# Feed-forward products by blocks of two by two: seven block products for eight, with the gated values sent through memory

## The chip, the cores and the metric

The kernel runs on one core of a Trainium2 chip. The metric is the device time of one launch in microseconds; three runs are shown, and their median is the time before. TensorE (PE) multiplies, VectorE (DVE), ScalarE (ACT) and GpSimd (POOL) do the elementwise work, SyncE (SP) issues transfers. One execution was recorded by the profiler; the rows below come from it.

## The reference, cut to what matters

The reference is one layer of a hybrid decoder trunk for 1024 prompt tokens and 8 samples, in float32: a combined input projection, sparse attention and a gated MLP mixer, a merge, a feed-forward block and a last gated embedding. The change lies in the feed-forward block:

```python
x = x + rms_norm(merge @ w_out, ln_mix_post)
h = rms_norm(x, ln_ffn_pre)                               # 1032 tokens x 1024
f = (silu(h @ w_ffn_gate) * (h @ w_ffn_up)) @ w_ffn_down  # 1024 -> 2816 -> 1024
x = x + rms_norm(f, ln_ffn_post)
```

## The kernel before

Features lie on the 128 partitions, the N = 1032 tokens along the free axis; a tensor of 1024 features is DC = 8 chunks of 128 x 1032. Every product is done in a three-pass form: each operand is split into an upper half (rounded to the matmul's fp32r type) and a lower half (the rest), and `split_tile` (line 579) adds upper x upper, upper x lower and lower x upper, for each chunk and for three column groups of NW = 344 tokens, into one of two accumulators in PSUM. A tile of 128 output features and 8 chunks is thus 72 matmuls.

`split_weights` (line 592) is GpSimd's: a cast of the 128 x 1024 weight tile W into WS (L595), then the subtraction that gives the lower half (L597). SP fetches each tile into one of two slots of W.

`ffn` (line 2219) goes through the 22 hidden tiles of 128 features in four parts (6, 6, 5, 5). In a part it does a gate tile and an up tile for each hidden tile; VectorE multiplies the gate tile by the norm R1 (L2409), ScalarE applies Silu (L2368), VectorE multiplies by R1 again (L2411) and by the up tile (L2416), and the result is split into AH (ScalarE, L2370) and AL (VectorE, L2418), which stay in SBUF. Then come eight down tiles with the part's 6 or 5 chunks; from the second part on VectorE adds them to F (L2428). ScalarE and VectorE collect squares of the last part's result for the next norm (`SquareSum`, L371 and L377).

The first tile is special. The mixer's norm is spread over the partitions by TensorE (`row_spread`, L540); chunk by chunk VectorE scales the mixer's result MX (L2394), adds it to x in MT (L2397) and splits the sum (L514 on ScalarE, L519 on VectorE); TensorE does that chunk's share of the first gate tile, and then the 18 one-column matmuls of `row_sums` (L532) on the chunk's squares from ScalarE (L2359), of which the second norm comes. x is kept in memory meanwhile (`kept`) and fetched back into X in the last part. The stage `ple` behind it begins with a barrier of all engines.

Each engine works strictly in the written order and waits on semaphores (`wait_ge`); SP and ACT issue their transfers in the same order.

## Time and profile before

| | us |
|---|---|
| median of 3 runs | 2164.44 |
| lowest and highest run | 2157.68, 2168.77 |
| span of the profiled execution | 2161.2 |
| TensorE busy | 2027.2 (94%) |
| VectorE busy | 768.8 (36%) |
| ScalarE busy | 547.0 (25%) |
| GpSimd busy | 624.2 (29%) |

The profiled execution's own time is given as its span, from the first to the last instruction. Busy shares are means over stages with different limits, so the stretches and the order of time below are read for the feed-forward stage alone (1189 to 1989 us of the span). A matmul's duration in a row covers its whole way through the array; the time that it costs in a stream is the distance to the start of the next one.

### The profile page before, as it was taken

To read this page: it belongs to the slowest core of one execution; us is meant where nothing else is said; L and a number is where in the kernel's file an instruction comes from. 1 tells how busy PE (TensorE), PEld (TensorE's weight loads), DVE (VectorE), ACT (ScalarE), POOL (GpSimd) and SP (SyncE) were. 2 spreads that over 40 slices of the span, in tenths; PEclk is the share of its full clock that TensorE was granted. 3 is DMA by queue.
4 is the path that set the end of the run, shared out by engine and by line. 5 is a ranking of instruction groups with operands and counts; after the bars stand their busy time and mean duration, and the time that the engine had idled before them with its cause. 6 is when DMAs were issued, how large, how long until landed. Compare 5 with 4: busy or idle time off the path is not lost. (4 is left out here: it accounts for less than half of the span.)

```text
span 2161.2 us, 33839 instructions
## 1 busy us (share of the span) xinstructions
PE 2027.2 (94%) x14020; PEld 1947.7 (90%) x14020; DVE 768.8 (36%) x1442; ACT 547.0 (25%) x997; POOL 624.2 (29%) x506
## 2 busy tenths in 40 slices
PE   7999989876899989999989899999999999998997
PEld 6999989853788879999989799999999999998797
DVE  4104443233778863122231522103211321332723
ACT  5121044322577771010021311110000000011423
POOL 2323200001445553323332222233333323321230
PEclk9999989977899999999999799999999999999998
DMA  6233365225100011111112311111112111114011
GB/s 239 60 98 113 93 237 212 105 109 209 47 2 2 2 55 41 48 44 45 39 49 98 118 40 46 44 56 42 41 44 59 43 36 58 49 31 151 29 35 79
DMA packets 160346, 159.35 MB, mean 74 GB/s; under 512 B 19768, under 2 KB 150402, under 8 KB 157346
## 3 DMA queue, kind: packets, MB, share of 16 engines
q1 hardware_dynamic: 157394, 119.85, 17.8%
q0 software_dynamic: 2304, 33.56, 4.0%
q10 hardware_dynamic: 528, 4.23, 0.5%
q8 instruction: 89, 1.46, 0.3%
q14 instruction: 31, 0.25, 0.0%
HBM read 136.50 MB, written 25.31 MB: 75 GB/s over the span
## 5 line engine op out<-in xcount | busy, mean ns | idle before, releaser
L587 PE MATMUL ffn_acc<-HH,WS 128*128 128x344 f32 x2112 | 395.7, 322 | 8.7 <-DVE HL L519 7.5
L595 POOL CAST WS<-W 128x1024 fp32r<-128x1024 f32 (+2 forms) x125 | 132.2, 1058 | 873.8 <-PE ffn_acc L587 539.6
L587 PEld LDWEIGHTS ffn_acc<-HH,WS 128*128 128x128 f32 x2112 | 345.0, 189 | 9.0 <-issue 7.6
L597 POOL TENSOR_TENSOR WS<-W,WS 128x1024 fp32r<-128x1024 f32 (+2 forms) x125 | 302.7, 2422 | 10.0
L587 PE MATMUL ffn_acc<-HL,WS 128*128 128x344 f32 x1056 | 225.3, 322 | 0.0
L587 PE MATMUL ffn_acc<-AH,WS 128*128 128x344 f32 x1056 | 195.4, 320 | 0.0
L587 PEld LDWEIGHTS ffn_acc<-HL,WS 128*128 128x128 f32 x1056 | 179.8, 190 | 0.0
L587 PE MATMUL proj_acc<-HH,WS 128*128 128x344 f32 x912 | 174.6, 324 | 5.2 <-DVE HL L519 5.2
L587 PEld LDWEIGHTS ffn_acc<-AH,WS 128*128 128x128 f32 x1056 | 171.7, 188 | 0.0
L587 PEld LDWEIGHTS proj_acc<-HH,WS 128*128 128x128 f32 x912 | 149.4, 190 | 5.9 <-issue 4.2
L587 PE MATMUL merge_acc<-HH,WS 128*128 128x344 f32 x768 | 146.9, 324 | 6.6 <-DVE HL L519 6.6
L587 PEld LDWEIGHTS merge_acc<-HH,WS 128*128 128x128 f32 x768 | 127.0, 191 | 7.0 <-issue 5.4
L587 PE MATMUL ffn_acc<-AL,WS 128*128 128x344 f32 x528 | 111.6, 319 | 0.0
L1898 POOL TENSOR_SCALAR Hr<-Hr,tiny,gtok 128x128 f32<-128x128 f32 (+7 forms) x129 | 84.7, 666 | 93.1 <-DVE tiny L1978 63.1
L2368 ACT ACTIVATE E<-E 128x1032 f32<-128x1032 f32 x22 | 23.5, 1067 | 334.9 <-DVE E L2409 334.9
L2409 DVE TENSOR_TENSOR E<-ffn_acc,R 128x1032 f32<-128x1032 f32 x22 | 27.1, 1232 | 221.8 <-PE ffn_acc L587 216.2
L587 PE MATMUL proj_acc<-HL,WS 128*128 128x344 f32 x456 | 97.2, 322 | 0.0
L587 PEld LDWEIGHTS ffn_acc<-AL,WS 128*128 128x128 f32 x528 | 88.5, 188 | 0.0
L587 PE MATMUL merge_acc<-HL,WS 128*128 128x344 f32 x384 | 82.3, 323 | 0.0
L2370 ACT ACTIVATE AH<-E 128x1032 f32 x22 | 23.5, 1068 | 227.9 <-DVE E L2416 227.9
L2416 DVE TENSOR_TENSOR E<-E,ffn_acc 128x1032 f32<-128x1032 f32 x22 | 27.0, 1229 | 151.2 <-PE ffn_acc L587 151.2
L2119 ACT ACTIVATE E<-E 128x1032 f32<-128x1032 f32 x16 | 17.1, 1066 | 243.6 <-DVE E L2137 243.6
(425 smaller groups left out, 3726.3 us busy)
## 6 DMA issues: line engine op xcount, KB each, us to landing
W<-in_w_in SPq DMA_DIRECT2D x30, 512.0 KB, 3.9
W<-in_w_ffn_gate SPq DMA_DIRECT2D x22, 512.0 KB, 3.9
W<-in_w_ffn_up SPq DMA_DIRECT2D x22, 512.0 KB, 3.8
W<-in_w_ffn_down SPq DMA_DIRECT2D x16, 384.0 KB, 3.2
W<-in_w_ffn_down SPq DMA_DIRECT2D x16, 320.0 KB, 2.9
kept_x<-Z SPq DMA_DIRECT2D x1, 4128.0 KB, 13.4
Z<-kept_x SPq DMA_DIRECT2D x1, 4128.0 KB, 14.9
kept_x<-Z ACTq DMA_DIRECT2D x1, 4128.0 KB, 11.9
```

The costliest lines, as they stand in the source:

```text
L587: last = k.nc.tensor.matmul(acc[:, s, n, 0:NW], k.WS[:, ws, part, c, :], src[:, c, n * NW:(n + 1) * NW], start=(c == 0 and part == 0 and s ...
L595: k.nc.gpsimd.tensor_copy(k.WS[:, ws, 0, 0:nk, :], w).then_inc(hi_done, 1)
L597: k.nc.gpsimd.tensor_tensor(k.WS[:, ws, 1, 0:nk, :], w, k.WS[:, ws, 0, 0:nk, :].bitcast(F32), ALU.subtract).then_inc(split_done, 1)
L1898: nc.gpsimd.tensor_scalar(x, x, li[s % 2][:, j:j + 1], k.gtok[:, t, 3 * h + r:3 * h + r + 1], ALU.mult, ALU.mult).then_inc(p_ready, 1)
L2119: nc.scalar.activation(SA[:, u % 2, :], SA[:, u % 2, :], ACT.Sigmoid).then_inc(sig, 1)
L2368: nc.scalar.activation(SL, SL, ACT.Silu).then_inc(silu_done, 1)
L2370: nc.scalar.activation(one(k.AH, m), tokens(GU), ACT.Copy).then_inc(a_hi, 1)
L2409: nc.vector.tensor_tensor(tokens(SL), acc[:, 0, :, 0:NW], tokens(k.R1[:]), ALU.mult).then_inc(scaled, 1)
L2416: nc.vector.tensor_tensor(tokens(GU), tokens(SL), acc[:, 1, :, 0:NW], ALU.mult).then_inc(gated, 1)
```

## The change

The feed-forward products go by blocks of two by two. For a hidden tile (a "unit", 22 of them) the weights are A11 and A12 (gate, input features 0 to 511 and 512 to 1023) and A21 and A22 (up); the activations are B11 and B12 (features 0 to 511, tokens 0 to 515 and 516 to 1031) and B21 and B22. Instead of eight block products there are seven, on sums of blocks: S1 = A21 + A22, S2 = S1 - A11, S3 = A11 - A21, S4 = A12 - S2, and T1 = B12 - B11, T2 = B22 - T1, T3 = B22 - B12, T4 = B21 - T2. Each product keeps the three passes and is 4 chunks x 3 passes x 2 halves of 258 tokens. The 16 down units (4 parts of 3, 3, 3 and 2 pairs of hidden chunks, 4 pairs of output tiles each) go the same way.

- GpSimd does the four sums and seven lower halves of each unit's weights, all of them operations with two inputs on 128 x 512 (384, 256 in the down parts); ScalarE makes the seven upper halves, into a ring of four slots (RING), each behind the product that used the slot last. SP fetches quarters of 128 x 512.
- Each product has two PSUM banks (BANK); banks 0, 2 and 4 serve two products of a unit. ScalarE copies two of the products to SBUF, VectorE joins the seven (`take` with one operand in PSUM, `join` and, from the second down part, `add` with both in SBUF).
- The gated values of a unit are stored to memory (`hidden`) by a transfer that ScalarE issues in the next unit, and are read back for each down part; there the operands are built anew (`early` on GpSimd, `late` and `prepare` on VectorE, `prepare` on ScalarE) while the last unit before the part runs.
- At the start the mix runs in 16 half chunks, the residual sum goes to GpSimd, and the operands are scaled by R1, which is limited to 1 in the stage before, inverted after it and multiplied by the second norm.
- X is fetched back behind product 1 of the last unit.

```diff
+RING = (0, 1, 2, 3, 0, 1, 2)
+BANK = (0, 2, 4, 6, 0, 2, 4)
...
+def block_product(k, acc, j, n, ready=None, first=0):
+    b, op = BANK[j], operand(k, j, n)
+    for c in range(n):
...
+        for part, low in ((0, 0), (0, 1), (1, 0)):
+            for h in range(2):
+                last = k.nc.tensor.matmul(acc[:, b + h, 0:QN], k.WR[:, RING[j], part, c, :], op[:, low, c, h * QN:(h + 1) * QN],
...
         def _(sp):
...
+            sp.wait_ge(product, 7 * LAST + 2)
             sp.dma_start(k.X[:].rearrange("p c t -> p (c t)"), k.kept).then_inc(x_back, 16)
...
         def _(pool):
+            def low(u, j, n):
+                a = (A11, A12, A21, A11, A12, None, A22)[j]
+                src = k.S3[:, 0:n, :] if a is None else k.WQ[:, a, 0:n, :]
+                pool.wait_ge(w_hi, 7 * u + (j + 1))
+                nc.gpsimd.tensor_tensor(k.WR[:, RING[j], 1, 0:n, :], src, k.WR[:, RING[j], 0, 0:n, :].bitcast(F32),
+                                        ALU.subtract).then_inc(w_lo, 1)
...
+            def unit(u, n):
+                low(u, 0, n)
+                sum3(u, n)
+                low(u, 1, n)
+                sum1(u, n)
+                sum2(u, n)
+                low(u, 2, n)
+                sum4(u, n)
+                for j in range(3, 7):
+                    low(u, j, n)
...
+            for i in range(DC):
+                residual(i)
+            sum1(0, 4)
+            sum2(0, 4)
+            low(0, 2, 4)
+            for i in range(DC, 2 * DC):
+                residual(i)
+            sum4(0, 4)
...
+            early(0)
+            unit(FT - 1, 4)
...
         def _(pe):
+            def unit(u, n, new=None):
+                for j in range(7):
+                    if j < 3:
+                        pe.wait_ge(taken, 5 * u - 2 + j)
+                    elif j == 3:
+                        pe.wait_ge(taken, 5 * u - 3)
+                    elif j == 5:
+                        pe.wait_ge(taken, 5 * u + 1)
+                    else:
+                        pe.wait_ge(copied, 2 * u + (1 if j == 4 else 2))
+                    if new is not None:
+                        pe.wait_ge(built, new + j + 1)
+                    product_of(u, j, n)
...
         def _(act):
+            def unit(u, n, n1, silu=False, storing=False, new=None, tile=None, last=False):
...
+                copy(u, 0, p1)
+                high(u, 4, n)
+                if storing:
+                    store(u)
...
+                act.wait_ge(product, 7 * u + 2)
+                high(u, 5, n)
...
+                copy(u, 2, p5)
+                high(u, 6, n)
...
+                act.wait_ge(product, 7 * u + 5)
+                if not last:
+                    high(u + 1, 0, n1)
...
+                if silu:
+                    act.wait_ge(equal, u + 1)
+                    nc.scalar.activation(SL, SL, ACT.Silu).then_inc(silu_done, 1)
+                act.wait_ge(product, 7 * u + 6)
+                if not last:
+                    high(u + 1, 1, n1)
...
+                    act.wait_ge(product, 7 * u + 7)
+                    high(u + 1, 2, n1)
+                    high(u + 1, 3, n1)
...
+            high(0, 4, 4)
+            for c in range(DC):
+                act.wait_ge(x_new, DC + c + 1)
...
                 nc.scalar.activation(k.sq[:, c % 2, :], k.MT[:, c, :], ACT.Square).then_inc(squared2, 1)
...
         def _(dve):
+            def take(out, a, b):
+                nc.vector.tensor_tensor(two(out), two(a), b, ALU.add).then_inc(taken, 1)
+            def join(out, a, b):
+                nc.vector.tensor_tensor(out, a, b, ALU.add).then_inc(joined, 1)
+            def prepare(p, j):
...
+                dve.wait_ge(b_hi, 28 + 7 * p + j + 1)
+                nc.vector.tensor_tensor(to[:, 1], src, to[:, 0].bitcast(F32), ALU.subtract).then_inc(built, 1)
...
+            def gate_unit(u, first=False, new=None):
+                if new is not None:
+                    prepare(new, 0)
...
+                take(SL[:, 0:HN], p1, slot[1])
+                if new is not None:
+                    late(new, 0)
+                    prepare(new, 1)
+                    prepare(new, 2)
+                    late(new, 1)
...
+                take(u2, p1, slot[3])
+                if new is not None:
+                    prepare(new, 3)
...
+                join(SL[:, HN:N], u2, p5)
...
+                take(SL[:, HN:N], SL[:, HN:N], slot[4])
...
+                nc.vector.tensor_tensor(SL, SL, k.R1[:], ALU.mult).then_inc(equal, 1)
+                if new is not None:
+                    prepare(new, 4)
...
+                take(u3, u2, slot[5])
...
+                nc.vector.tensor_tensor(SL, SL, k.R1[:], ALU.mult).then_inc(rescaled, 1)
...
+                join(GU[:, HN:N], u3, p5)
...
+                take(GU[:, 0:HN], u3, slot[6])
...
+                nc.vector.tensor_tensor(GU, SL, GU, ALU.mult).then_inc(gated, 1)
+                if new is not None:
+                    prepare(new, 5)
+                    prepare(new, 6)
```

A down unit on VectorE has the same order, with the result's chunks in F in place of SL and GU, without the products with R1, with up to four `add` and in the last part the sums of squares.

## Rows read from the trace of the kernel before

**Rows 1.** Stretches: from:to, length, busy us (instructions) of PE, PEld, DVE, ACT, POOL, PE clock, DMA share, GB/s
```profile
1189.00:1246.00 57.00, 46.12 (x275) 45.05 (x275) 31.86 (x33) 19.87 (x21) 10.98 (x6) 0.73 0.34 121
1246.00:1984.10 738.10, 738.10 (x4680) 738.00 (x4680) 181.28 (x119) 70.31 (x65) 220.83 (x146) 1.00 0.16 49
```

**Rows 2.** Groups by line, stage matmuls: shapes, count, busy us, mean ns, idle before
```profile
L587 PE MATMUL ffn_acc<-HH,WS 128*128 128x344 f32 x2112 | 395.7, 322 | 8.7 <-DVE HL L519 7.5 <-ACT R L2363 1.1
L587 PE MATMUL ffn_acc<-HL,WS 128*128 128x344 f32 x1056 | 225.3, 322 | 0.0
L587 PE MATMUL ffn_acc<-AH,WS 128*128 128x344 f32 x1056 | 195.4, 320 | 0.0
L587 PE MATMUL ffn_acc<-AL,WS 128*128 128x344 f32 x528 | 111.6, 319 | 0.0
```

**Rows 3.** Order of time (start, length, engine, line): 254-column matmuls of the compression
```profile
331.51 0.28 PE L1058 MATMUL cmp_pre<-HH,HL 128*128 128x254 f32 x1
...
334.92 0.28 PE L1059 MATMUL cmp_pre<-HL 128*128 128x254 f32 x1
```

**Rows 4.** Groups by line and shape, GpSimd's two-input operation
```profile
L2097 POOL TENSOR_TENSOR WB<-W,WB 128x512 fp32r<-128x512 f32 x15 | 19.3, 1290 | 1.2
L597 POOL TENSOR_TENSOR WS<-W,WS 128x768 fp32r<-128x768 f32 x16 | 29.6, 1852 | 1.3
```

**Rows 5.** Groups by line and shape: VectorE, ScalarE
```profile
L2428 DVE TENSOR_TENSOR Z<-Z,ffn_acc 128x1032 f32 x24 | 29.5, 1229 | 124.7 <-PE ffn_acc L587 124.7
L2411 DVE TENSOR_TENSOR E<-E,R 128x1032 f32<-128x1032 f32 x22 | 46.2, 2102 | 24.9 <-ACT E L2368 24.9
L377 DVE TENSOR_TENSOR E<-E 128x1032 f32<-128x1032 f32 x8 | 9.9, 1233 | 11.8 <-ACT E L371 11.8
L563 DVE RECIPROCAL tiny<-tiny 128x9 f32<-128x9 f32 x3 | 0.6, 216 | 0.1
L2370 ACT ACTIVATE AH<-E 128x1032 f32 x22 | 23.5, 1068 | 227.9 <-DVE E L2416 227.9
L1872 ACT ACTIVATE Z<-att_tp 128x512 f32<-128x512 f32 x40 | 21.2, 603 | 0.9 <-PE att_tp L1807 0.9
L2368 ACT ACT_TABLE_LOAD x6 | 7.7, 1283 | 0.1
```

**Rows 6.** Order of time in the last stage: VectorE and GpSimd with operands in SBUF
```profile
2004.65 1.95 DVE L2564 TENSOR_TENSOR X<-X,Z 128x1032 f32<-128x1032 f32 x1
2005.59 3.21 POOL L597 TENSOR_TENSOR WS<-W,WS 128x1024 fp32r<-128x1024 f32 x1
2006.52 3.37 DVE L2561 SCALAR_TENSOR_TENSOR Z<-Z,gains,R 128x1032 f32<-128x1032 f32 x1
```

**Rows 7.** Order of time: start and end of the feed-forward stage
```profile
1197.49 1.29 DVE L2394 SCALAR_TENSOR_TENSOR Z<-Z,gains,ffn_acc 128x1032 f32<-128x1032 f32 x1 [4.37 <-PE ffn_acc L540]
1205.31 1.20 PE L587 MATMUL ffn_acc<-HH,WS 128*128 128x344 f32 x3 [7.53 <-DVE HL L519]
1208.02 3.53 PE L532 MATMUL ffn_aux<-ones,E 128*128 128x1 f32 x18
...
1230.87 1.97 PE L532 MATMUL ffn_aux<-ones,E 128*128 128x1 f32 x18
1240.86 3.91 PE L540 MATMUL ffn_acc<-ident,tiny 128*128 128x128 f32 x18 [0.88 <-ACT tiny L567]
1245.90 0.74 PE L587 MATMUL ffn_acc<-HH,WS 128*128 128x344 f32 x3 [1.12 <-ACT R L2363]
...
1987.21 1.23 DVE L377 TENSOR_TENSOR E<-E 128x1032 f32<-128x1032 f32 x1 [1.46 <-ACT E L371]
```

**Rows 8.** Stretch of the start: from:to, length, PE busy us (matmuls), PE clock, DMA share, GB/s
```profile
1205.00:1221.00 16.00, 15.70 (x68) 0.51 0.07 21
```

**Rows 9.** Transfers by line: engine, count, KB each, us to landing
```profile
X<-kept_x SPq DMA_DIRECT2D x1, 4128.0 KB, 12.5
```

More of the change, by code:

```diff
@@ L2215, in _, with operand, half, two @@
                 squares.add(dve, m, m % 2)
+            dve.wait_ge(bounded, 1)
             dve.wait_ge(squares.summed, DC + 2)
+RING = (0, 1, 2, 3, 0, 1, 2)
+BANK = (0, 2, 4, 6, 0, 2, 4)
+def operand(k, j, n):
+    return k.OP[j][:, 0:2 * n * HN].rearrange("p (a c t) -> p a c t", a=2, c=n)
+def half(ap, m, h):
+    return ap[:, bass.ds(m, 1), h * HN:(h + 1) * HN].rearrange("p a (n w) -> p (a n) w", n=2)
+def two(ap):
+    return ap.rearrange("p (n w) -> p n w", n=2)
+def block_product(k, acc, j, n, ready=None, first=0):
+    b, op = BANK[j], operand(k, j, n)
+    for c in range(n):
+        if ready is not None:
+            ready[0].wait_ge(ready[1], first + c + 1)
+        for part, low in ((0, 0), (0, 1), (1, 0)):
+            for h in range(2):
+                last = k.nc.tensor.matmul(acc[:, b + h, 0:QN], k.WR[:, RING[j], part, c, :], op[:, low, c, h * QN:(h + 1) * QN],
+                                          start=(c == 0 and part == 0 and low == 0), stop=(c == n - 1 and part == 1))
+    return last
 def ffn(k):
@@ L2237, in ffn @@
[L2237 to L2245 removed]
+        flat = acc[:, 4:7].rearrange("p n w -> p (n w)")[:, 0:N]
+        flat2 = acc[:, 6:8].rearrange("p n w -> p (n w)")
+        flat2s = acc[:, 1, 300:300 + B]
+        slot = [acc[:, b:b + 2, 0:QN] for b in BANK]
@@ new lines, in _ @@
+            low(0, 5, 4)
+            for c in range(4):
+                pool.wait_ge(t_two, c + 1)
+                pool.wait_ge(built, 4 + c + 1)
+                nc.gpsimd.tensor_tensor(k.MX[:, c + 4, 0:HN], k.MX[:, c + 4, 0:HN], k.MX[:, c, 0:HN], ALU.subtract).then_inc(t_four, 1)
+            low(0, 6, 4)
+            with pool.Fori(1, FT - 1) as u:
+                unit(u, 4)
+            early(0)
+            unit(FT - 1, 4)
+            for p, (n, m0, u0) in enumerate(parts):
+                with pool.Fori(0, 3) as i:
+                    unit(i + u0, n)
+                if p < len(parts) - 1:
+                    early(p + 1)
+                unit(u0 + 3, n)
@@ new lines, in _ @@
+            pe.wait_ge(copied, 1)
+            for t in range(9):
+                m = P if t < TT else B
+                to = flat2[:, t * P:t * P + m] if t < TT else flat2s
+                last = nc.tensor.matmul(to, roots[1].rs[0:m, t:t + 1].to_broadcast([m, P]), k.ident[0:m, 0:m], start=True, stop=True)
+            last.then_inc(spread, 1)
+            pe.wait_ge(r_done, 3)
+            product_of(0, 3, 4, (pe, built), 12)
+            product_of(0, 4, 4, (pe, built), 16)
+            pe.wait_ge(taken, 1)
@@ new lines, in _ @@
+            act.wait_ge(product, 6)
+            high(1, 1, 4)
+            act.wait_ge(product, 7)
+            high(1, 2, 4)
+            high(1, 3, 4)
+            with act.Fori(1, FT - 1) as u:
+                unit(u, 4, 4, silu=True, storing=True)
+            unit(FT - 1, 4, DOWN[0], silu=True, storing=True, new=0)
+            for p, (n, m0, u0) in enumerate(parts):
+                for i in range(4):
+                    end = i == 3
+                    unit(u0 + i, n, DOWN[p + 1] if end and p < 3 else n, storing=(p == 0 and i == 0),
+                         new=p + 1 if end and p < 3 else None, tile=2 * i if p == 3 else None, last=(u0 + i == LAST))
@@ new lines, in _ @@
+            for c in range(4):
+                first_low(4, c, k.MX[:, c + 4, HN:N])
+            for c in range(4):
+                first_low(5, c, k.MX[:, c, HN:N])
+            for c in range(4):
+                first_low(6, c, k.MX[:, c + 4, 0:HN])
+            dve.wait_ge(r_done, 3)
+            gate_unit(0, first=True)
+            with dve.Fori(1, FT - 1) as u:
+                gate_unit(u)
+            gate_unit(FT - 1, new=0)
+            for p in range(len(parts)):
+                if p == len(parts) - 1:
+                    squares.start(dve)
+                for i in range(4):
+                    down_unit(p, i, p + 1 if i == 3 and p < 3 else None)
```

552 lines of the change are left out of this document (384 added, 168 removed).

## The prediction

> **What bounds the kernel now.** I read first the table of stretches over the feed-forward stage: from 1246 to 1984.1 us TensorE is busy for all of 738.10 us, at full clock, with 4680 matmuls, 0.1577 us each [rows 1]. The groups by line say that the stage has 2112 + 1056 + 1056 + 528 = 4752 of them, all 344 columns wide [rows 2]; the 72 that are missing, the first tile, lie in the stretch before, where TensorE waits for the norm. So this stage is bound by matmul columns alone, GpSimd and VectorE are idle for two thirds of it, and fewer columns are worth time only as long as that stays so.
>
> **What a 258-column matmul costs.** No row has that width. The nearest are 344 columns (0.1577 us) and 254 columns: from 331.51 to 334.92 us stand 29 intervals of one row each, 0.1176 us [rows 3]. The slope between them gives 0.1176 + 4 x 0.00045 = 0.1194 us. One block product of a gate/up unit is 4 chunks x 3 passes x 2 halves = 24 matmuls, 2.87 us; a unit is seven of them, 20.06 us, against 144 x 0.1577 = 22.71 us now. The down units of three chunks take 126 matmuls, 15.04 us (a product 2.15), those of two 84, 10.03 us (1.43). In all 5544 matmuls, 662 us for 749: the change can bring 87 us if TensorE stays the bound.
>
> The Trainium skill (TensorE: Matmul & The Clock Gate, Back-to-back issue gap) gives columns / 2.4 + 2.5 ns, which would be 146 ns for 344 columns where the rows show 158; by it a 258-column matmul would take 110 ns, the units below that wait on TensorE for part of their time would lose some 17 us in all, and the forecast would be 2213. The measurement decides here.
>
> **What GpSimd and VectorE must now do.** Now GpSimd splits each weight tile alone with two instructions. After the change it does 11 two-input operations per unit (seven lower halves, four sums), ScalarE makes the upper halves, and VectorE has five additions out of PSUM, two or more joins in SBUF and the three products with R1 and GU. Durations: GpSimd's two-input operation takes 1.29 us for 512 columns and 1.85 for 768 [rows 4], so 0.17 us + 2.19 ns a column: 1.01 for 384, 0.73 for 256, 3.56 for 1548. VectorE takes 1.23 us for 1032 columns undisturbed; ScalarE 1.07 for 1032 and 0.60 for 512 [rows 5].
>
> The decisive reading is how the two engines meet. VectorE's 1032-column sum with one operand in PSUM takes 1.23 us always, but with both in SBUF 2.10 on average [rows 5]. The order of time shows why: GpSimd's operation of 2005.59 ends at 2008.80, VectorE's of 2006.52 at 2009.89, 1.09 later; VectorE's of 2004.65 ended at 2006.60 and GpSimd's 2.20 after that [rows 6]. A two-operand SBUF operation on VectorE and one on GpSimd exclude each other, first come first served. Thus both engines together have one queue of such work: 1.09 us for 1032 columns on VectorE (0.55 for 516, 1.62 for 1548), GpSimd's own durations beside it.
>
> **A gate/up unit.** That queue holds 11 x 1.29 + 3 x 1.09 + 2 x 0.55 = 18.6 us of 20.06: it fits, but not where it falls. The weight ring has four slots, so slots 0 to 2 are filled for the next unit only behind products 4, 5 and 6, and in those same products VectorE has its three 1032-column products. I walk it from the end of product 4 (0). ScalarE's upper half is ready at 0.98, low 0 runs to 2.35, VectorE's SL x R1 to 3.4, sum 3 to 4.65; Silu ends at 4.57 and the upper half 1 behind it at 5.17; VectorE's second SL x R1 has the queue to 5.75, low 1 to 7.0, the join to 7.6, sum 1 to 8.85, SL x GU to 9.95, sum 2 to 11.2, low 2 to 12.55. TensorE wants low 2 after products 5, 6, 0 and 1, at 11.46, and gets it at 12.7: 1.24 us of stall. Afterwards GpSimd recovers (low 3 is just in time). So a unit takes 21.3 us; bounds 20.06 (everything hidden) and 22.6 (a table load of ScalarE ahead of Silu in each round, 1.28 us [rows 5], falls into the same chain). 20 such units: 426.0 for 454.2, **-28**.
>
> **The four refills.** The operands of a down part are single-buffered: operand j is rewritten between product j of the last unit and product j of the next, by one ScalarE copy and one VectorE subtraction of 1548 columns, plus two sums on VectorE and two on GpSimd (3.56 each). In the last gate unit that is 9 x 1.62 + 2 x 3.56 = 21.7 us on top of 18.6 in a queue that has 20.06: 20.3 over. Walking it, the two early sums delay low 0 by 2.5 us, then the additions that free banks 0, 2 and 4 stand on VectorE behind six, seven and seven of the long operations; product 0 of the next unit starts 6 us late, products 2 and 3 another 3.7 and 3, and 20.5 us is lost in all. The same walk for a down unit (15.04 us, fewer own operations, part of the early sums in the idle time before) gives 15; with the four additions of the later parts 17; for the last part, with 1032 columns, 11. Lower bound: with no exclusion at all, VectorE alone still has six long operations and four short ahead of product 0's bank, 4 us late each time. Upper: 25 each. The last gate unit is 40.6 for 22.7, **+18**.
>
> **Down units.** Part 1: no stall, 15.04. Parts 2 and 3: four more SBUF additions of 0.55 fall into the same chain; it gives 1.0 us of stall, 16.05. Part 4 has 11 x 0.73 + 6 x 0.55 + 2 x 1.09 (the squares) = 13.5 us in the queue for 10.03 us of matmul; with an estimated 1 us for the hand-overs 14.5. Sum: (4 x 15.04 + 15) + (3 x 16.05 + 15.04 + 17) + (3 x 16.05 + 15.04 + 11) + 4 x 14.5 = 287.6 for 1584 x 0.1577 = 249.8, **+38**. The stores and reloads of gated values run beside this: 528 KB each and none is waited for within a unit.
>
> **The start.** Now VectorE begins the mix at 1197.49, the second norm's mean is ready behind the last row sums, the spread at 1240.86 takes 3.91, and the second tile begins at 1245.90 [rows 7], so gate and up of tile 0 are done at 1257.3. Afterwards the mix runs in 16 halves: per half GpSimd 1.3 (the residual, in the shared queue), VectorE 0.7 (1.29 for the whole width [rows 7]), 0.6 and for eight of them another 0.6. That is 2.6 us each for eight, three weight operations of GpSimd between (3.9), 2.0 for the other eight: the last at about 1237. ScalarE's squares come only behind the upper half 4, whose sum 4 GpSimd does after all 16 residuals: the first square ends at 1240.8, and only then follow eight times 18 row sums. They take 3.53 us at half clock, 1.97 at full [rows 7]; TensorE has idled some 15 us by then, and after the 7.53 us of idle time now its clock was 0.51 for 16 us [rows 7, 8]. So 28 us (lower bound 16): the mean at 1269.5. Then product 2 at half clock 5.4 (the nine matmuls of 344 from 1205.31 to 1208.02 took 0.30 each; the root is ready meanwhile), the spread 3.9, the two products with R1 1.6: product 3 starts at 1280.4 and the unit ends 14.3 later (product 5 waits 2.8 for the last operand), 1294.7: **+37**, lower bound +20. The 1032-column reciprocal on VectorE (216 ns for nine columns [rows 5], so at most 25 us) is hidden by the row sums. The limit on R1 in the stage before is 1.2 us beside ScalarE's first copy: nothing.
>
> **The end.** Now X is fetched long before the end (12.5 us for 4128 KB [rows 9]); afterwards it is issued after product 1 of the last unit, five products (10.4) and a tail of 4.3 (1984.1 to 1988.4 now [rows 1, 7]) before the end, 14.7 us: **+1**, at most +4.
>
> **Sum.** 37 - 28 + 18 + 38 + 1 = +66 us on the profiled execution's 2161.2: 2227. The median of the runs shown lies 3.2 above that execution, so 2230.
>
> **Rivals.** (1) *TensorE stays the bound*, faster: the shared queue always gives way in time. Gates 21 x (20.06 - 22.71) = -56, down 220.7 - 249.8 = -29, refills 4 x 4 = 16, start +20: -49, 2115. For it: each unit's queue has 1.5 us to spare, and a chain 1.24 us shorter removes the stall. Against: the exclusion is plain in [rows 6], and part 4 and the refills are over capacity whatever the order. It decides at low 2: 11.46 us after product 4. 0.13. (2) *The stalls cost the clock*: gaps of 4 us and more at each refill put TensorE at half clock as after the gap of now [rows 8]; products there take twice the time, some 10 us per refill and a few at the start: +45, 2275. Against: in a refill the queue, not TensorE, sets the end. 0.12. (3) *The gains and losses cancel*: the lock binds at the refills alone (40), the start costs 20, gates -56: about 2164, 0.08. (4) That the matmul doesn't shrink with its columns is excluded by [rows 3].
>
> **How the numbers follow.** Forecast 0.67 at 2230, its own range 2185 to 2275; clock 0.12, cancel 0.08, TensorE-bound 0.13. A measurement tells about 0.5%, 11 us, from no change: faster 0.13, same 0.08, slower 0.79. The range leaves out rival 1 and the far end of rival 2: 2155 to 2285.
>
> **What would show it.** Matmul starts 0.119 us apart inside products; TensorE idle in each gate unit ahead of product 2, waiting for GpSimd; VectorE's SBUF products at 1.8 us and more, its PSUM additions at 0.7; idle stretches of 10 to 20 us in all at four refills, waiting for VectorE; row sums at 3.5 us late in the start. I am wrong if the gate loop runs at 20.1 us a unit, or if the refills cost under 5 us each.

## The result and the profile after

| | us | ratio to before |
|---|---|---|
| before, median of 4 runs | 2165.11 (2157.68 to 2168.77) | |
| after, median of 4 runs | 2225.67 (2217.18 to 2228.89) | 1.0279, 95% [1.0251, 1.0307] |
| forecast | 2230, range 2155 to 2285 | |

The change is slower by 2.8%. The profiled execution of after spans 2225.2 us (2161.2 before): 64.0 us to be explained. First the stretches of after (from:to, length, then busy us and instructions of PE, PEld, DVE, ACT and POOL, the granted clock of TensorE as a share of 2.4 GHz, DMA share, GB/s; PEld is TensorE's loading of weights); before had one stretch of 738 us with TensorE never idle here [rows 1].

```profile
1246.00:1304.00 58.00, 51.18 (x274) 50.03 (x274) 35.22 (x40) 22.27 (x34) 17.03 (x12) 0.61 0.20 82
1304.00:1720.00 416.00, 408.49 (x3350) 404.41 (x3349) 209.25 (x201) 127.27 (x201) 338.96 (x218) 1.00 0.26 80
1720.00:1736.00 16.00, 3.84 (x23) 3.64 (x22) 2.81 (x4) 0.00 (x0) 10.72 (x6) 0.66 0.23 91
1736.00:1773.00 37.00, 29.69 (x212) 28.76 (x212) 29.46 (x20) 19.23 (x24) 28.79 (x17) 0.87 0.16 55
1773.00:1990.00 217.00, 188.48 (x1462) 186.23 (x1463) 156.57 (x135) 77.08 (x124) 186.55 (x137) 0.93 0.25 81
1990.00:2048.00 58.00, 48.24 (x334) 46.72 (x332) 51.05 (x57) 20.77 (x40) 38.78 (x38) 0.87 0.28 101
2048.00:2225.20 177.20, 153.50 (x888) 139.73 (x888) 75.81 (x63) 60.86 (x62) 35.00 (x16) 0.93 0.18 60
```

Only the gate/up units (second stretch) are near the full rate; there GpSimd is busy for 339 of 416 us. From 1736 to 2048 TensorE waits in every stretch while VectorE and GpSimd stand at 67 to 88%; in the 16 us ahead of that nearly everything waits (the third place below). The last stretch, all that follows the feed-forward stage, is 177 us as before. Where the time went, by the starts of the products (unit 0 is the first gate/up unit, 22 the first down unit):

| part | before | after | difference |
|---|---|---|---|
| start of the program to the end of unit 0 | 1257.3 | 1303.65 | +46.4 |
| the other gate/up units and the first down unit | 493.9 | 479.6 | -14.3 |
| the other down units | 232.8 | 264.2 | +31.4 |
| the rest | 177.1 | 177.7 | +0.6 |

(Before: 21 x 22.71 = 476.9 and, of the 249.8 us of down tiles, the share 3/44 of the first unit's chunks, 17.0; after: 1303.65 to 1783.22 and on to 2047.46.) The mix begins at 1199.96 in after and at 1197.49 in before [rows 7]; it lies between 1193.9 and 1200.8 in the executions below, so some 2.5 of the 46.4 belong to the stages ahead.

Now three places in order of time (start, length, engine, line; in brackets the idle time before and what ended it; rows of the other engines are left out). First the start:

```profile
1239.54 1.71 POOL L2398 TENSOR_TENSOR WQ<-WQ 128x512 f32<-128x512 f32 x1
1241.28 0.63 ACT L2522 ACTIVATE WR<-WQ 128x512 fp32r<-128x512 f32 x1 [15.95 <-POOL WQ L2398]
1241.82 2.00 ACT L2609 ACTIVATE E<-Z 128x1032 f32<-128x1032 f32 x2
1242.92 29.11 PE L542 MATMUL ffn_acc<-ones,E 128*128 128x1 f32 x144 [10.83 <-ACT E L2609]
...
1275.76 6.59 DVE L2838 RECIPROCAL R<-R 128x1032 f32<-128x1032 f32 x1
1282.65 0.22 DVE L573 RECIPROCAL tiny<-tiny 128x9 f32<-128x9 f32 x1
1283.17 4.30 PE L2497 MATMUL ffn_acc<-ident,tiny 128*128 128x128 f32 x18 [5.26 <-ACT tiny L577]
```

ScalarE waits 15.95 us for the fourth weight sum before it may make upper half 4, and only then the squares; the 144 one-column matmuls follow as one block of 29 us at half clock (the 0.50 behind the five engines in its stretch):

```profile
1243.00:1272.00 29.00, 29.00 (x145) 28.67 (x145) 9.24 (x10) 9.65 (x12) 7.08 (x5) 0.50 0.31 124
```

Then VectorE's long reciprocal of R1 stands ahead of the small one that the norm needs, so the spread begins only at 1283.17. Second, a gate/up unit, from the end of a product 4 (1652.95) to product 2 of the next unit:

```profile
1653.85 1.23 DVE L2705 TENSOR_TENSOR Z<-Z,R 128x1032 f32<-128x1032 f32 x1
1653.93 2.31 POOL L2375 TENSOR_TENSOR WR<-WQ,WR 128x512 fp32r<-128x512 f32 x1 [3.60 <-ACT WR L2522]
1656.21 1.28 POOL L2383 TENSOR_TENSOR S<-WQ 128x512 f32<-128x512 f32 x1
1656.63 1.94 DVE L2711 TENSOR_TENSOR Z<-Z,R 128x1032 f32<-128x1032 f32 x1
1657.45 2.28 POOL L2375 TENSOR_TENSOR WR<-WQ,WR 128x512 fp32r<-128x512 f32 x1
1658.50 1.78 DVE L2658 TENSOR_TENSOR Z<-E 128x516 f32<-128x516 f32 x1
1659.69 1.74 POOL L2388 TENSOR_TENSOR WQ<-WQ 128x512 f32<-128x512 f32 x1
1660.92 1.61 DVE L2721 TENSOR_TENSOR Z<-Z 128x1032 f32<-128x1032 f32 x1
1661.51 2.16 POOL L2393 TENSOR_TENSOR WQ<-WQ 128x512 f32<-128x512 f32 x1
1663.63 1.28 POOL L2375 TENSOR_TENSOR WR<-WQ,WR 128x512 fp32r<-128x512 f32 x1
1664.96 3.26 PE L2259 MATMUL ffn_acc<-OP,WR 128*128 128x258 f32 x25 [0.31 <-POOL WR L2375]
```

The two engines take turns: GpSimd's operation that takes 1.28 alone takes 2.31, 2.28, 1.74 and 2.16 where VectorE has one of its own with two operands in SBUF. Product 2 waits for lower half 2, the GpSimd row of 1663.63, and that is TensorE's only wait in a unit: product 2 starts 3.35 us after product 1, the others 2.88 to 2.98 after the one before. Third, the first refill:

```profile
1725.20 3.45 POOL L2422 TENSOR_TENSOR E<-Z 128x1548 f32<-128x1548 f32 x1 [12.43 <-DMA Z<-hidden]
1728.73 3.44 POOL L2424 TENSOR_TENSOR Z<-Z 128x1548 f32<-128x1548 f32 x1
1733.44 22.83 PE L2259 MATMUL ffn_acc<-OP,WR 128*128 128x258 f32 x168 [12.16 <-POOL WR L2375]
...
1747.80 2.86 DVE L2666 TENSOR_TENSOR OP<-Z,OP 128x1548 fp32r<-128x1548 f32 x1
```

GpSimd has the two early sums of `early(0)` in front of the last gate unit's weights, and sits 12.43 us waiting for the gated values, which SP fetches only behind all weights of that unit; no weights, no product: TensorE stands for 12.16 us. Then VectorE's 1548-column subtractions (2.86 where GpSimd works beside them) set the pace of the next two units, 25.3 and 24.5 us for 20.3 and 15.2; run 4 tests that.

### The profile page after: what moved, and what is told of

It reads as the page before. It is cut to its first block and busy times, and to the rows that moved or that the text cites. A ratio compares the mean times of both kernels' runs of the same rounds, so it can differ in the third digit from the quotient of the medians.

```text
span 2225.2 us, 37413 instructions
## 1 busy us (share of the span) xinstructions
PE 1999.2 (90%) x14812; PEld 1907.3 (86%) x14812; DVE 1087.2 (49%) x1794; ACT 736.0 (33%) x1351; POOL 1052.2 (47%) x804
## 5 line engine op out<-in xcount | busy, mean ns | idle before, releaser
L2259 PE MATMUL ffn_acc<-OP,WR 128*128 128x258 f32 x5544 | 712.4, 292 | 85.1 <-DVE Z L2655 33.3
L2259 PEld LDWEIGHTS ffn_acc<-OP,WR 128*128 128x128 f32 x5544 | 700.7, 197 | 96.3 <-POOL WR L2375 36.4
L2375 POOL TENSOR_TENSOR WR<-WQ,WR 128x512 fp32r<-128x512 f32 (+2 forms) x228 | 329.5, 1451 | 163.7 <-ACT WR L2522 163.5
L2522 ACT ACTIVATE WR<-WQ 128x512 fp32r<-128x512 f32 (+2 forms) x228 | 130.2, 572 | 438.0 <-POOL WQ L2388 168.2
L605 POOL CAST WS<-W 128x1024 fp32r<-128x1024 f32 x49 | 61.2, 1249 | 300.8 <-PE proj_acc L597 148.4
L607 POOL TENSOR_TENSOR WS<-W,WS 128x1024 fp32r<-128x1024 f32 x49 | 141.5, 2887 | 3.9
L2655 DVE TENSOR_TENSOR E<-E,ffn_acc 128x516 f32<-128x516 f32 x76 | 52.5, 690 | 163.6 <-PE ffn_acc L2259 163.2
L2129 ACT ACTIVATE E<-E 128x1032 f32<-128x1032 f32 x16 | 17.1, 1066 | 243.6 <-DVE E L2147 243.6
L597 PE MATMUL out_acc<-HH,WS 128*128 128x344 f32 x384 | 72.8, 325 | 5.5 <-DVE HL L2223 5.5
L597 PEld LDWEIGHTS proj_acc<-HL,WS 128*128 128x128 f32 x456 | 77.2, 190 | 0.0
L2081 PE MATMUL merge_acc<-BH,WB 128*128 128x344 f32 x384 | 74.8, 324 | 2.6 <-DVE ONL L2136 2.6
## 6 DMA issues: line engine op xcount, KB each, us to landing
Z<-kept_x SPq DMA_DIRECT2D x1, 4128.0 KB, 16.4
```

The lines of the kernel that those rows point to most:

```text
L597: last = k.nc.tensor.matmul(acc[:, s, n, 0:NW], k.WS[:, ws, part, c, :], src[:, c, n * NW:(n + 1) * NW], start=(c == 0 and part == 0 and s ...
L605: k.nc.gpsimd.tensor_copy(k.WS[:, ws, 0, 0:nk, :], w).then_inc(hi_done, 1)
L607: k.nc.gpsimd.tensor_tensor(k.WS[:, ws, 1, 0:nk, :], w, k.WS[:, ws, 0, 0:nk, :].bitcast(F32), ALU.subtract).then_inc(split_done, 1)
L2081: last = nc.tensor.matmul(acc[:, 1, n, 0:NW], k.WB[:, part, c, :], src[:, c, n * NW:(n + 1) * NW], start=(c == 0 and part == 0 and src is ...
L2259: last = k.nc.tensor.matmul(acc[:, b + h, 0:QN], k.WR[:, RING[j], part, c, :], op[:, low, c, h * QN:(h + 1) * QN], start=(c == 0 and part ...
L2375: nc.gpsimd.tensor_tensor(k.WR[:, RING[j], 1, 0:n, :], src, k.WR[:, RING[j], 0, 0:n, :].bitcast(F32), ALU.subtract).then_inc(w_lo, 1)
```

## The experiments

Theory A is that of the prediction, corrected by what the trace of after shows: a few named waits stand on the path one behind the other, nearly all of them on the queue that GpSimd and VectorE share or on an order written by hand, and each can be taken off by itself. The rivals, as theory B of each run: the engine's own work fills its time whatever the order; the waits cover one another; the cost is memory traffic or clock.

Each ratio is against runs of the kernel before that were timed beside it (medians 2160 to 2162 us). After's own ratio is 1.0279, so 0.001 below that is 2.2 us given back, and this is the figure in us behind each ratio of runs 1 to 7. The 95% intervals are 0.0016 to 0.0028 to either side, so the difference of two ratios is uncertain by about 0.0035, some 7 us. Where a run changes no more than that (2, 3 and 6), the lengths of the units in its trace carry the reading, and the ratio only agrees with them.

**1. The reload of the first down part earlier.**

```diff
             for u in range(1, FT):
                 gates(u)
+                if u == 15:
+                    sp.wait_ge(stored, 16 * 12)
+                    for x in range(6):
+                        sp.dma_start(k.F[:, 2 + x, :], k.hidden[:, x * N:(x + 1) * N]).then_inc(raw_in, 16)
-            sp.wait_ge(stored, 16 * 12)
-            for x in range(6):
-                sp.dma_start(k.F[:, 2 + x, :], k.hidden[:, x * N:(x + 1) * N]).then_inc(raw_in, 16)
```

> The six transfers that bring the first down part's gated values back are issued after the weights of unit 15 instead of after those of unit 21; nothing else. Theory A (GpSimd waits for these transfers ahead of its two early sums, and all that follows waits for GpSimd): the idle 12.2 us of TensorE ahead of unit 21 falls to some 2.5 us, as the sums then run in GpSimd's idle time, and the whole run is 10 us shorter, about 2216. Theory B (the shared queue of GpSimd and VectorE is over its capacity in this refill, so what is won ahead of unit 21 is lost behind it): units 21 and 22 grow by as much, and the run is within 3 us of 2225.7.

Measured 2211.59, ratio 1.0227 [1.0207, 1.0247]: -11, as theory A had it. Units 20 to 22 take 72.7 us for 82.9. The idle 12.16 us ahead of unit 21 are gone from its trace:

```profile
1706.92 3.52 POOL L2423 TENSOR_TENSOR E<-Z 128x1548 f32<-128x1548 f32 x1
1710.52 3.87 POOL L2425 TENSOR_TENSOR Z<-Z 128x1548 f32<-128x1548 f32 x1
1716.67 3.15 PE L2259 MATMUL ffn_acc<-OP,WR 128*128 128x258 f32 x24 [1.18 <-POOL WR L2376]
```

The early sums run without a wait for memory and cost TensorE 1.18 us. Unit 21 is 27.6 us long then (25.3 in after), as the rewriting is still there.

**2. The reciprocal ahead of the half sums.** VectorE makes it after its first four half sums, while TensorE is at the row sums.

```diff
+                if c == 0:
+                    nc.vector.reciprocal(k.R1[:], k.R1[:]).then_inc(r_done, 1)
                 first_low(2, c, k.turn[c % 2])
-            nc.vector.reciprocal(k.R1[:], k.R1[:]).then_inc(r_done, 1)
```

> VectorE inverts R1 behind its first four half-width sums instead of behind the lower halves of product 2, so in the time in which it waits for ScalarE's squares. Theory A (the 6.6 us reciprocal stands between the mean and the second root): the root follows the mean within 4 us instead of 10, the spread starts when product 2 has ended, some 5 us earlier than now, and the first unit and the run end 5 us earlier, about 2221. Theory B (as the prediction had it, the reciprocal is hidden): no change in the end of unit 0.

Measured 2219.02, ratio 1.0258 [1.0241, 1.0275]: -4.5, which the ratio alone could not tell from nothing; unit 0 is 91.7 us long for 96.25, which is theory A. The reciprocal stands at 1248.36 there and takes the same 6.59 us.

**3. The squares ahead of upper half 4.**

```diff
             copy(0, 0, p1)
-            high(0, 4, 4)
...
             act.dma_start(k.kept, k.Z[:, 0:DC * N]).then_inc(spilled, 16)
+            high(0, 4, 4)
```

> ScalarE makes upper half 4 behind its eight squares instead of ahead of them; nothing else. Theory A (the squares wait for sum 4, that is for all 16 residuals, and the row sums behind them run at half clock, 3.6 us a chunk, because nothing else runs on TensorE): the first row sums start at about 1228 instead of 1242.9, still take 3.6 us each, the mean comes 15 us earlier, and unit 0 ends 12 to 15 us earlier: about 2212. Theory B (the row sums are paced by the squares, at one each 2 us): they end earlier still, at about 1245, 25 us earlier.

Measured 2215.43, ratio 1.0247 [1.0230, 1.0264]: -7, half of what was expected. Unit 0 is 90.2 us long for 96.25: product 2 begins 61.2 us after the mix for 72.4, but the rest of the unit takes 5.1 us more. TensorE's rows there:

```profile
1259.54 1.00 PE L2259 MATMUL ffn_acc<-OP,WR 128*128 128x258 f32 x6 [1.38 <-DVE OP L2806]
...
1268.52 4.01 PE L2497 MATMUL ffn_acc<-ident,tiny 128*128 128x128 f32 x18 [6.04 <-ACT tiny L577]
...
1283.11 12.06 PE L2259 MATMUL ffn_acc<-OP,WR 128*128 128x258 f32 x76 [3.12 <-DVE Z L2655]
```

The waits for VectorE's lower halves (L2806) inside product 2 and for its first addition (L2655), which stands behind the last lower half, are new or longer: in after part of these operations were made beside the row sums, and here they end last. The spread still waits for the reciprocal, 6.04 us for 5.26.

**4. The rewriting narrowed.** The seven subtractions of a refill compute 64 of 516 columns each; the other lower halves of the down operands are left as they were.

```diff
-                nc.vector.tensor_tensor(to[:, 1], src, to[:, 0].bitcast(F32), ALU.subtract).then_inc(built, 1)
+                nc.vector.tensor_tensor(to[:, 1, :, 0:64], src[:, :, 0:64], to[:, 0, :, 0:64].bitcast(F32), ALU.subtract).then_inc(built, 1)
```

> VectorE's seven subtractions in each of the four refills of the down operands cover 64 columns of a chunk instead of 516, so that most of the lower halves are left out; everything else stays. Theory A (the refills are lost to VectorE's long two-operand operations in the queue that it shares with GpSimd): of the 13 to 17 us that each of the refills ahead of units 22, 26 and 30 costs and the 8 us ahead of unit 34 nearly all goes, 35 to 45 us in all, about 2185; the 12.2 us ahead of unit 21 stays. Theory B (GpSimd's early sums or ScalarE's seven copies of 1.5 us bind): at least half of it stays, 2205 or more.

Measured 2185.21, ratio 1.0102 [1.0086, 1.0119]: -38, against theory B. Units 21 and 22 take 22.6 and 16.4 us (25.3 and 24.5 in after), 25 and 26 17.3 and 15.3 (24.3 and 17.1), 29 and 30 20.3 and 16.8 (26.7 and 17.7). The two stretches are units 29 and 30, in after and here:

```profile
1890.90:1935.30 44.40, 35.20 (x252) 34.57 (x253) 39.85 (x33) 18.67 (x25) 35.78 (x25) 0.85 0.20 61
```
```profile
1865.50:1902.70 37.20, 34.09 (x253) 33.67 (x254) 28.76 (x33) 18.56 (x25) 29.63 (x25) 0.91 0.26 81
```

VectorE's 39.85 busy us of 44.4 fall to 28.76, and GpSimd, on which nothing was changed, from 35.78 to 29.63. What TensorE waits for VectorE's additions out of PSUM (L2655) from the first refill on (1720 to 2048 us in after, 1715 to 2008 here), in us, times and longest, falls likewise:

```profile
PE ffn_acc L2259 <- DVE Z L2655: 33.1, 10, 9.0
```
```profile
PE ffn_acc L2259 <- DVE Z L2655: 13.6, 7, 3.0
```

**5. The three products narrowed.** This asks for the shared queue alone.

```diff
-                nc.vector.tensor_tensor(SL, SL, k.R1[:], ALU.mult).then_inc(equal, 1)
+                nc.vector.tensor_tensor(SL[:, 0:64], SL[:, 0:64], k.R1[:, 0:64], ALU.mult).then_inc(equal, 1)
```

and so for the second product with R1 and for SL x GU.

> Of VectorE's three 1032-column products in each gate/up unit (twice SL times R1, then SL times GU) only the first 64 columns are computed; the other 968 columns of the gated values are left as they are. Theory A (these products and GpSimd's weight operations wait for each other, and that makes the operand of product 2 late by 0.45 us in each unit): GpSimd's 512-column operations shorten towards 1.27 us although nothing on GpSimd is changed, the unit goes from 20.81 to 20.3 us, 20 units give -10, and the unit of the first refill loses some 2 us less: about 2213 (ratio 1.024). Theory B (GpSimd's own eleven operations, or ScalarE's upper halves, set the time of product 2): the unit stays at 20.8, about 2225.

Measured 2204.50, ratio 1.0206 [1.0179, 1.0233]: -16, more than expected. Each unit is 20.26 us long, without a wait. Groups of GpSimd's lower halves from 1350 to 1680 us (count, busy us, mean ns, idle time before), of after and of this kernel:

```profile
L2375 POOL TENSOR_TENSOR WR<-WQ,WR 128x512 fp32r<-128x512 f32 x96 | 155.2, 1623 | 57.4 <-ACT WR L2522 57.4
```
```profile
L2375 POOL TENSOR_TENSOR WR<-WQ,WR 128x512 fp32r<-128x512 f32 x98 | 125.7, 1290 | 98.8 <-ACT WR L2522 98.8
```

The same instructions on GpSimd take 1623 ns beside VectorE's 1032-column products and 1290 beside 64-column ones, which is the 1290 of [rows 4]. The excess over the -12 of units 1 to 19 lies mostly in the first refill: unit 22 takes 20.1 us for 24.5.

**6. The third sum later, first try.** S3 = A11 - A21 equals A22 - S2, so it need not be made before A21 is overwritten; `sum3` reads those two here, and the edits for that are not shown.

```diff
...
                 low(u, 0, n)
-                sum3(u, n)
                 low(u, 1, n)
                 sum1(u, n)
                 sum2(u, n)
                 low(u, 2, n)
                 sum4(u, n)
+                sum3(u, n)
                 for j in range(3, 7):
                     low(u, j, n)
```

> Nothing is left out: the third weight sum is made as A22 - S2 behind the fourth, instead of as A11 - A21 ahead of the first. Theory A (the chain of GpSimd's operations ahead of the operand of product 2 is 0.45 us too long, the total of the shared queue still fits into a unit): 1.27 us less ahead of product 2, the unit goes to 20.3 us, and 20 units give -10; in the down units of two chunks the same place loses about 1 us less, four times: about 2212 (ratio 1.023). Theory B (the queue is full as a whole, so the order of its work can't help): the wait moves to product 5, whose operand the third sum now feeds, and the unit stays at 20.8: about 2225.

Measured 2229.85, ratio 1.0312 [1.0288, 1.0336]: +7, which neither theory had (1.023 and no change). Product 2 is in time, and product 3 starts 3.50 us after it instead of 2.90; a unit is 20.97 us long for 20.81:

```profile
1518.64 1.28 POOL L2391 TENSOR_TENSOR WQ<-WQ 128x512 f32<-128x512 f32 x1
1519.89 1.28 POOL L2397 TENSOR_TENSOR S<-WQ 128x512 f32<-128x512 f32 x1
1521.13 2.52 POOL L2375 TENSOR_TENSOR WR<-WQ,WR 128x512 fp32r<-128x512 f32 x2
1522.46 1.71 PE L2259 MATMUL ffn_acc<-OP,WR 128*128 128x258 f32 x12 [0.43 <-POOL WR L2375]
```

Sum 4 and sum 3 stand between lower halves 2 and 3, which makes 3 x 1.28 us of GpSimd between the operands of two products that are 2.9 apart. So the list had no room at that one place; whether it has some elsewhere is for run 8.

**7. Four changes at once** (1, 2, 3 and 6).

> Nothing is left out: the early reload of the first down part, VectorE's reciprocal ahead of the last half sums, ScalarE's upper half 4 behind the squares, and the late third sum, all in one. Theory A (the four stalls are separate places of one path, each of which ends later than everything else): the gains add up, -11, -4.5 and -7 as measured alone and -10 for the units: about 2193 (ratio 1.014), still slower than the kernel before because the four refills of the operands and the units of two chunks keep their stalls (about 53 us). Theory B (the gains cover the same waits): 2203 or more.

Measured 2207.37, ratio 1.0207 [1.0183, 1.0232]: -15.6. The four alone give -11.2 - 4.5 - 6.9 + 7.1 = -15.5. They add up, closer than the intervals would let one ask; the expectation was missed by the third sum of run 6 alone. In unit 0 the two changes give 13.3 us together (82.97 for 96.25) and 4.5 and 6.1 alone.

**8. The third sum behind lower half 3.** The edit is against run 7; with it SP fetches A11 one lower half later, which is not shown.

```diff
...
                 sum4(u, n)
-                sum3(u, n)
-                for j in range(3, 7):
+                low(u, 3, n)
+                sum3(u, n)
+                for j in range(4, 7):
```

> As the run with the four changes, with one difference: the third weight sum stands behind lower half 3, not ahead of it (and the reload of A11 waits for lower half 4). Nothing is left out. Theory A (there the sum only pushed the wait from product 2 to product 3, since lower half 3 is wanted one product later; GpSimd's list as a whole fits): no wait ahead of product 2 or 3, the unit 20.26 instead of 20.97 us, 20 times -14; the down units of three chunks 15.2 instead of 16.1, some -6: about 2187 (ratio 1.012), still slower than the kernel before, by the refills and the units of two chunks. Theory B (the shared queue is full in every unit, wherever the sum stands): 2203 or more.

Measured 2191.09, ratio 1.0129 [1.0106, 1.0151]. From unit 2 to 19 TensorE has no idle time at all, every unit 20.26 us:

```profile
1310.20:1674.80 364.60, 364.60 (x3026) 364.60 (x3025) 181.68 (x181) 112.44 (x180) 308.63 (x199) 1.00 0.27 87
```

GpSimd works 308.6 of 364.6 us there: the list fits, in this order. The gate/up loop is now what rival 1 asked for, and the kernel is still 1.3% slower than before, by the refills (units 20 to 22 take 73.1 us for 55.7), the down units and the start.

**9. Blocks for gate and up, whole tiles for down.** The down products go back to `split_tile`'s form, 344 columns, parts of 6, 6, 5 and 5 chunks, with operands in two sets of buffers in turn: behind each down tile one chunk of the next part, fetched back from memory, is split, the upper half by ScalarE and the lower by VectorE (`lower`). The start is put in another order: on VectorE whole chunks, the residual there and not on GpSimd; on TensorE the row sums between the first products' chunks; the reciprocal in the stage before. The third sum stands as in run 8. The cores of the edits on VectorE and TensorE:

```diff
+                    nc.vector.tensor_tensor(one(k.F, m), one(k.F, m), result(t), ALU.add).then_inc(acc_free, 1)
...
+                    lower(p, x, FIRST + q, k.stage[q % 4])
...
+            for c in range(DC):
+                if c + 1 < DC:
+                    mix(c + 1)
+                residual(c)
+                if c:
+                    first_low((c - 1) // 4, (c - 1) % 4, k.MX[:, c - 1, 0:HN])
+                ease(c)
...
+                row_sums(k, acc[:, 7, 0:9], k.sq[:, c % 2, :], first=False, last=False).then_inc(summed2, 1)
```

> Nothing is left out. Gate and up stay in blocks (seven products for eight, 258 columns); the down products go back to whole 344-column tiles in parts of 6, 6, 5 and 5 chunks, whose operands are built from the gated values in memory into two sets of buffers in turn, so no operand is rewritten between two products. The third weight sum stands behind lower half 3 instead of ahead of it. In the start, the mix, the residual and the scaling run over whole chunks on VectorE, the row sums stand between the first products' chunks, the reciprocal is made in the stage before, and the half sums that GpSimd made are VectorE's. Theory A (the blocks lose at the refills, in the down units and in the start, and win only in the gate/up units): the units take 20.3 us, 21 of them -51 against the kernel before; the start ends some 10 us later than the 1257.3 of before (28 operations of about 0.7 us and the root on VectorE behind the last scaled chunk); the passage to the down tiles costs about 4; the down tiles take the 249.8 us of before: -37, about 2123 (ratio 0.983). Theory B (what was lost at the refills is memory traffic and clock, not VectorE's rewriting, and comes back at the passage and in the tiles): down tiles over 260 us and 2145 or more.

Measured 2127.99, ratio 0.9844 [0.9813, 0.9875]: faster than both, and theory A but for unit 1. Unit 0 ends 69.9 us after the mix begins (59.8 before, 103.7 in after), units 2 to 21 take 20.26 us each, the down tiles 252. Unit 1 took 26.08:

```profile
1268.05 1.07 ACT L2611 ACTIVATE Z<-Z 128x1032 f32<-128x1032 f32 x1 [3.86 <-DVE Z L2677]
1269.02 0.62 ACT L2519 ACTIVATE WR<-WQ 128x512 fp32r<-128x512 f32 x1
1271.56 3.16 PE L2266 MATMUL ffn_acc<-OP,WR 128*128 128x258 f32 x24 [1.74 <-POOL WR L2380]
```

ScalarE waits 3.86 us for the first Silu's input with the next upper half queued behind it, and TensorE waits for the lower half that follows from that one.

**10. The same with that order mended.** The edit is against run 9. In the last gate/up unit VectorE also makes the lower halves of chunks 2 and 3 of the first down part ahead of the second product with R1, which is not shown.

```diff
             high(1, 0)
-            act.wait_ge(equal, 1)
-            nc.scalar.activation(SL, SL, ACT.Silu).then_inc(silu_done, 1)
             act.wait_ge(product, 6)
             high(1, 1)
+            act.wait_ge(equal, 1)
+            nc.scalar.activation(SL, SL, ACT.Silu).then_inc(silu_done, 1)
```

> As the run with blocks for gate and up and whole tiles for down, with two orders changed; nothing is left out. ScalarE makes the upper half 1 of unit 1 ahead of the first Silu (there it stood behind it, and unit 1 took 26.08 us for 20.26), and VectorE builds the lower halves of chunks 2 and 3 of the first down part ahead of the second product with R1 (TensorE waited 1.7 us for chunk 3). Theory A: unit 1 about 21, the first down tile without that wait: -6 in all, about 2121 (ratio 0.981). Theory B (unit 1 is late by VectorE's queue of the start, not by ScalarE's order): 2127.

Measured 2122.51 (2120.68 to 2122.67), ratio 0.9815 [0.9798, 0.9832]; unit 1 takes 21.88 us for 26.08, which is theory A. The stretches are the start, the gate/up units 1 to 21, the down tiles and the rest:

```profile
1197.00:1265.70 68.70, 59.56 (x333) 58.61 (x333) 63.56 (x79) 30.50 (x47) 15.78 (x10) 0.63 0.20 77
1265.70:1693.90 428.20, 426.20 (x3529) 425.62 (x3529) 219.17 (x216) 136.62 (x215) 361.09 (x233) 1.00 0.26 84
1693.90:1945.90 252.00, 249.94 (x1584) 249.57 (x1584) 83.29 (x55) 31.79 (x31) 80.33 (x62) 1.00 0.29 96
1945.90:2120.30 174.40, 152.85 (x890) 140.07 (x888) 73.68 (x60) 61.00 (x62) 35.01 (x16) 0.94 0.18 61
```

TensorE is idle for 2 us in each of the two long stretches. Before needed 476.9 us for what takes 428.2 here, and the start gives 10 of that back. The memory traffic of the gated values is in this kernel too, 96 GB/s in the down tiles, which take 252.0 us for 249.8.

## Why the prediction was right, step by step

The forecast of 2230 was 4.3 above the result. Its two sides missed by some 10 us each, with opposite signs: the start cost 9 more than forecast, and units 1 to 37 took 743.8 us for 754.2. That the two cancel is luck, as nothing in the prediction ties them to each other. Step by step:

- **The matmul**: 0.1194 forecast. A product of 24 starts 2.88 to 2.90 us before the next, 0.1205 each; three chunks 2.17, two 1.45. Right. The formula of the Trainium skill (TensorE: Matmul & The Clock Gate, Back-to-back issue gap), which the page gives for isolated matmuls, would again have said 110 ns, and no product here shows that; the prediction used it without that condition.
- **The shared queue** was the decisive reading and right. VectorE's additions out of PSUM take 0.69 us on average (L2655); its three products in SBUF take 1.23, 1.91 and 1.61 on average (the sign in the prediction, 1.8 and more, holds for one of them), and its joins 0.69 or 1.78 (mean 1.24). Run 5 shows the other side. The Trainium skill (SBUF — State Buffer, Summary: rules for kernel authors) says that an operation with two SBUF inputs on VectorE and one of GpSimd that reads SBUF block each other, the second until the first has finished; the trace agrees.
- **The unit**: 21.3 forecast, 20.81 measured, with the stall at the place named, ahead of product 2 and behind GpSimd. Its size was the miss, 1.24 by the walk and 0.45 to 0.55 measured. But for its first two entries, which changed places, the walk's order is that of the trace: counted from 1652.95, sum 3 ends at 4.54 (walk 4.65), lower half 1 at 6.78 (7.0), sum 1 at 8.48 (8.85), sum 2 at 10.72 (11.2), lower half 2 at 11.96 (12.55). A pair of one operation on each engine takes 2.24 us where the walk had 1.25 + 1.10; five steps of about 0.1 make the 0.6. The mechanism was right, its durations were a twentieth too long. 20 units were 8 us cheaper.
- **The refills**: forecast 20.5, 15, 17 and 11, measured 26.6, 13.5, 16.9 and 7.8 (units 20 to 22, 24 to 26, 28 to 30 and 32 to 33, over 20.81 for unit 20, 20.27 for unit 21 and 15.21 for a down unit). The mechanism is shown by run 4. The step that failed is in the first: it reckoned the two early sums as GpSimd's work and not as work that waits for SP, whose fetch is written behind the last unit's weights. The rule to count what queues behind a moved step was applied to GpSimd and not to SP. Run 1 takes that wait off, 10.2 us in its trace, and leaves 16.4 for the rewriting, 4 less than the walk. That it and two later ones came out lower was an error of the size; the likely reason, which no run tests, is that the walk let each late bank cost TensorE its whole lateness.
- **Down units**: the two units of parts 2 and 3 that no refill touches (27 and 31) took 15.21 and 15.50 for the 16.05 forecast; over six units that is 5 us. Why is argued only: GpSimd's lower halves of 384 columns take 1.30 us on average here, those of 512 1.62, and the same chain has room. Part 4 took 14.6 a unit for 14.5, but not as summed, and that it fits is luck: unit 36 has 10.1 us of matmuls, 2.5 of waiting for VectorE (L2655) and 1.5 from the clock, for which the prediction had no term, and in run 5 it took 12.72, less than the 13.5 that the sum put into the queue. No row stands behind the 1 us for the hand-overs.
- **The start**: +37 forecast, +46.4 measured, 2.5 of which lie ahead of the stage. The order, squares behind sum 4, row sums of 29 us at half clock, was right: the first square ends and the row sums begin at 1242.9 for 1240.8. The failed step is one sentence: "The 1032-column reciprocal on VectorE (...) is hidden by the row sums". It stands behind lower halves that wait for ScalarE, which is in the squares; so it began at 1275.76, after the last row sum, took 6.59 us, and kept TensorE waiting for 5.26. Run 2 took it off: unit 0 is 4.5 shorter.
- **The end**: +1 forecast, +0.6.
- **Rival 1** fell because the queue does not give way in the order written; run 8 shows that it does in another, so its loop was possible. Its total of 2115 was not reached by any of these orders: run 8 stands at 2191, by the refills, part 4 and the start.
- **Rival 2** fell by its total, 2275, but what it named is there, and the forecast had put it at nothing. From 1720 to 2047 in after, 218 matmuls start 0.18 to 0.26 us after the one before, for 0.1205 at full rate. That is 20.6 us, of the 83 by which units 20 to 37 exceed back-to-back products; the waits are the other 63. It is 5.5, 3.2, 4.0 and 0.4 us at the four refills, not 10 each, and 1.5 to 2.3 in each unit of part 4. In a refill such slow products may hide behind the queue, as the prediction argued; in part 4 they don't. These are unit 36 of after and of run 5, in which nothing of this unit was changed; its one long wait is 2.5 us in both:

```profile
2019.06:2033.24 14.18, 11.88 (x87) 11.68 (x86) 12.28 (x14) 5.70 (x12) 10.47 (x12) 0.88 0.13 38
```
```profile
1995.94:2008.66 12.72, 10.38 (x86) 10.18 (x85) 12.16 (x14) 5.71 (x12) 10.96 (x12) 1.00 0.14 42
```

- **Rival 3** asked for a cheap start and cheap refills and had neither. Its own sum was short, too: gates -56, refills 40 and start 20 leave out the down units, which would gain 29 under its condition, so that it should have stood at about 2140.

What stays open:

- Units 35 and 36 keep the full clock in some executions (unit 36 in runs 4 and 5, unit 35 in run 5) and lose it after the same wait in others. Why is not known; it moves the total by some 3 us.
- Block products for the down part with two sets of operand buffers were not tried. A down unit of three chunks that nothing delays takes 15.21 us, and the share of the whole tiles that it replaces 17.03 (108 matmuls at 0.1577), so how much of the loss of the down units belongs to the blocks and how much to the single buffers is not shown.
- Whether the start of run 10 (69.8 us) can go below that of before (59.8). From 1204 to 1244 VectorE is busy for 37.9 of 40 us there, and TensorE for 39.4 at half clock, so a full clock alone would give little.

## What to carry to other kernels

Fewer columns on TensorE pay only where the engines that make the operands keep up product by product: write each engine's list against the moments at which the products want its results, as nearly the same list gave 20.26, 20.81 or 20.97 us a unit by where one 1.28 us operation stood. Use block products where the activations are split once and used for many weights (the gate/up units: 20.26 for 22.71 us), not where the operand must be rebuilt in its only buffer for a few products (four units a part here). For a step that is moved, ask of each of its inputs who issues it, and what that issuer does first.

## What the runs showed of the hardware

- VectorE's reciprocal costs 6.59 us for 1032 columns, 6.4 ns a column, where an addition takes 1.2; for nine columns it took 0.22.
- The 144 one-column matmuls in a row stay at half clock for all of their 29 us (3.6 a set of 18), though TensorE counts as busy throughout. The expectation of run 3 gave as the reason that nothing else runs beside them, and run 10 does not bear that out: there each set alternates with six block matmuls of 258 columns, each set takes 3.5, and the clock stays at 0.50 for 40 us. In before, where they alternate with nine matmuls of 344 columns, a set took 3.5 at first and 1.97 later [rows 7], and the clock rose to 1.00. What decides it is not shown. The start of run 10, and of before from 1221 on:

```profile
1204.00:1244.00 40.00, 39.39 (x193) 38.92 (x193) 37.92 (x39) 18.30 (x27) 10.22 (x6) 0.50 0.32 126
```
```profile
1221.00:1239.60 18.60, 18.60 (x152) 18.35 (x151) 8.97 (x9) 7.40 (x7) 1.49 (x2) 1.00 0.34 143
```

- GpSimd's two-input operation loses its time to VectorE without any semaphore between them: the only sign in the profile is its mean, 1623 for 1290 ns.
